# First operand built pair by pair from PSUM between the units of the first block, its load split around the first weights, column sums at two norms only

### Which function is being tuned?

```python
def rms_norm(x, gain):
    xf = x.astype(jnp.float32)
    y = xf * lax.rsqrt(jnp.mean(xf * xf, axis=-1, keepdims=True) + EPS)
    return (y * gain.astype(jnp.float32)).astype(x.dtype)

def hybrid_mixer(xn, w_in, lb, hgrn_onorm, attn_qnorm, attn_knorm, w_out):
    proj = xn @ w_in            # xn: 256 x 2048, w_in: 2048 x 8272
    ...

h = h + hybrid_mixer(rms_norm(h, norm_mix[l]), w_in[l], ...)
```

### What was edited?

- x is loaded in two parts, after the small loads of the gains: its first 512 columns ahead of the first weight chunk, the other 1536 behind it.
- TensorE turns the first two pairs of tiles ahead of the first unit, and the others one by one behind units 0 to 5 of the first block. ScalarE makes the high part straight from PSUM, VectorE copies the pair into `hT` and makes the low part, also from PSUM. Unit u waits for pair u.
- ScalarE makes units 0 and 1 of the weights behind the second pair, and one more unit behind each pair after it; the squares come after that, each followed by one more unit, and go to `proj`. The first norm's sums and root move from the first block to the middle of the second.
- All four blocks of the first product are written out.
- The column sums are made at the first norm and at the one ahead of `cmp_kv`; the three others (ahead of `cross_q`, `up0` and `pool_qm`) leave them out.

```diff
@@ -143,6 +143,7 @@
         evacuated = sem("evacuated")
         gains_in = sem("gains_in")
         tokens_in = sem("tokens_in")
+        tokens_rest_in = sem("tokens_rest_in")
         misc_in = sem("misc_in")
         out_stored = sem("out_stored")
         consts_ready = sem("consts_ready")
@@ -367,8 +368,11 @@
         GATED_FIRST = (3, 0, 1, 2)
         BESIDE_MEM0 = units_of("pool_in")[:16]
 
+        FIRST_COLS = 512
         LEAD = 4
         LEAD_FROM = (0, 0, 0, 1, 2, 2, 3, 4, 4)
+
+        FIRST_LEAD_FROM = (0, 0, 2, 3, 4, 5, 6, 7, 8)
 
         ROPED = 2
         HID = ("cmp_hid_k", "cmp_hid_v")
@@ -402,8 +406,6 @@
             x_rows = a["x"].rearrange("a (h p) n -> p (a h) n", p=P)
             mem_rows = a["mem"].rearrange("a (h p) n -> p (a h) n", p=P)
             mem2_rows = a["mem_2"].rearrange("a (h p) n -> p (a h) n", p=P)
-            sp.dma_start(tokens, x_rows).then_inc(tokens_in, 16)
-
             row = 0
             def gain(name, rows, view, slot):
                 nonlocal row
@@ -422,6 +424,7 @@
                 gain(name, 1, a[name], 1)
             row = 0
             gain("cmp_pe_2", 64, a["cmp_pe_2"].rearrange("i l d -> (i l) d"), 2)
+            sp.dma_start(tokens[:, :, 0:FIRST_COLS], x_rows[:, :, 0:FIRST_COLS]).then_inc(tokens_in, 16)
             def stream(name, source):
 
                 g = PLAN[name]
@@ -434,6 +437,8 @@
                             sp.wait_ge(low_ready, need + more)
                         dst = ring[:, j, 0:g.rows * g.width].rearrange("p (k n) -> p k n", k=g.rows)
                         sp.dma_start(dst, source(n, j)).then_inc(landed[j], 16)
+                        if g.b0 == 0 and isinstance(n, int) and n == 0 and j == 0:
+                            sp.dma_start(tokens[:, :, FIRST_COLS:D], x_rows[:, :, FIRST_COLS:D]).then_inc(tokens_rest_in, 16)
 
                 peel = g.blocks if g.blocks < 3 or name == "out0" else int(g.b0 == 0)
                 for n in range(peel):
@@ -717,18 +722,18 @@
                 turned[0] += 1
 
             pe.wait_ge(tokens_in, 16)
-            for n in range(KT // 2):
+            for n in range(2):
                 turn_row(n)
 
             normed = [0]
 
-            def norm_sum(squares=scratch):
+            def norm_sum(squares=scratch, columns=False):
 
                 pe.wait_ge(norm_folded, normed[0] + 1)
                 for k in range(4):
-                    pe.matmul(bank[4][:, 0:T], ones[:, :], squares[:, k * T:k * T + T], start=(k == 0),
-                              stop=(k == 3), skip_group_check=True)
-                for h in range(TH):
+                    mm = pe.matmul(bank[4][:, 0:T], ones[:, :], squares[:, k * T:k * T + T], start=(k == 0),
+                                   stop=(k == 3), skip_group_check=True)
+                for h in range(TH if columns else 0):
                     for k in range(4):
                         t = k * T + h * P
                         mm = pe.matmul(bank[4][:, T + 2 * h:T + 2 * h + 2], squares[:, t:t + P], ones[:, 0:2],
@@ -824,7 +829,19 @@
                         pe.wait_ge(evacuated, PLAN["nsa_qm"].g0 + 1)
                     attend_step(which, which[0] + n)
 
-            product("hgrn_qf", features_unit, operand, made=x_made["mix"], sums=norm_sum)
+            g = PLAN["hgrn_qf"]
+            for n in range(4):
+                group_free(g.g0 + n)
+                for u in range(8):
+                    if n == 0:
+                        pe.wait_ge(rows_kept, u + 1)
+                    if n == 1 and u == 4:
+                        norm_sum(pair_tile(16, 16), columns=True)
+                    features_unit(g, g.b0 + n, u, pair_of(g.g0 + n), operand, 4 * (u // 2), KT)
+                    if n == 0 and u == 0:
+                        pe.wait_ge(tokens_rest_in, 16)
+                    if n == 0 and u < 6:
+                        turn_row(u + 2)
             product("hgrn_v", tokens_unit, operand)
 
             def hgrn_step(s, more):
@@ -1005,7 +1022,7 @@
             product("out0", features_unit, lambda kt: operand(4 * GATED_FIRST[kt // 4] + kt % 4), made=x_made["pool_y"])
 
 
-            product("cmp_kv", features_unit, operand, made=x_made["kv"], sums=norm_sum)
+            product("cmp_kv", features_unit, operand, made=x_made["kv"], sums=lambda: norm_sum(columns=True))
             swaps = [0]
 
             def swap_halves(x, width):
@@ -1175,19 +1192,21 @@
                 then(act.activation(out, mean_of, ACT.Ln, scale=1.0 / n, bias=eps_col[:, 0:1]))
                 return act.activation(out, out, ACT.Exp, scale=-0.5)
 
-            def norm_squared(name=None, squares=scratch):
+            def flat_h(t):
+                return hT[:, t:t + 4, :].rearrange("p a t -> p (a t)")
+
+            def norm_squared(name, squares=scratch):
 
                 for c in range(4):
-                    if name:
-                        act.wait_ge(evacuated, PLAN[name].g0 + c + 1)
-                    act.activation(squares[:, c * 1024:c * 1024 + 1024],
-                                   hT[:, 4 * c:4 * c + 4, :].rearrange("p a t -> p (a t)"), ACT.Square)\
+                    act.wait_ge(evacuated, PLAN[name].g0 + c + 1)
+                    act.activation(squares[:, c * 1024:c * 1024 + 1024], flat_h(4 * c), ACT.Square)\
                        .then_inc(norm_squares, 1)
 
-            def root():
-
+            def root(columns=False):
+
+                n = T + 2 * TH if columns else T
                 act.wait_ge(norm_sums, normed[0] + 1)
-                inverse_root(scale_all[:, :], bank[4][:, 0:T + 2 * TH], D).then_inc(norm_root, 1)
+                inverse_root(scale_all[:, 0:n], bank[4][:, 0:n], D).then_inc(norm_root, 1)
                 normed[0] += 1
 
             def row_squares(n):
@@ -1227,9 +1246,9 @@
                            .then_inc(head_root, 1)
                     high(len(steps[BATCH]))
 
-            turned = [KT // 2]
-
-            def rows_high_parts(cols):
+            turned = [0]
+
+            def rows_high_parts(cols, lead=LEAD_FROM):
 
                 for n in range(KT // 2):
                     m = turned[0]
@@ -1240,7 +1259,7 @@
                                               scale=gains[:, 0, cols.start + t:cols.start + t + 1])
                     last.then_inc(rows_high, 1)
                     turned[0] += 1
-                    high(LEAD_FROM[n + 1] - LEAD_FROM[n])
+                    high(lead[n + 1] - lead[n])
 
             def exps(n):
                 it = items[n]
@@ -1280,13 +1299,18 @@
                         for t in (36, 40, 44):
                             act.activation(pair_tile(t, 4), pair_tile(t, 4), ACT.Silu).then_inc(silu_ready, 1)
 
-            high(UNITS)
-            act.wait_ge(rows_kept, 8)
-            norm_squared()
+            act.wait_ge(gains_ready, 1)
+            rows_high_parts(G_MIX, FIRST_LEAD_FROM)
+            for c in range(4):
+                act.wait_ge(rows_kept, 2 * c + 2)
+                act.activation(pair_tile(16 + 4 * c, 4), flat_h(4 * c), ACT.Square).then_inc(norm_squares, 1)
+                high(1)
 
             act.wait_ge(hg_dve, 1)
             act.activation(lower[:, 0:8], lower[:, 8:16], ACT.Sigmoid).then_inc(hg_act, 1)
-            high_parts("hgrn_qf", root)
+            high(4)
+            root(columns=True)
+            high(20)
             high_parts("hgrn_v")
             act.wait_ge(evacuated, PLAN["hgrn_v"].g0)
             for hg in range(4):
@@ -1301,8 +1325,10 @@
                     if s != len(LEVELS):
                         act.wait_ge(hg_exp, exps_before(hg, s) + 1)
                         act.activation(hg_decay, hg_decay, ACT.Exp).then_inc(hg_exp, 1)
-                    if s < 8:
+                    if s < 7:
                         high(2)
+                    else:
+                        high(1)
             high_parts("idx_tail")
             act.wait_ge(evacuated, PLAN["gate_q_k"].g0 + 2)
             for t in (16, 20):
@@ -1380,7 +1406,7 @@
 
 
             norm_squared("out0")
-            high_parts("cmp_kv", root)
+            high_parts("cmp_kv", lambda: root(columns=True))
             high_parts("sel_k")
             act.wait_ge(rope_angle, 1)
             act.activation(rope_s[:, :], rope_s[:, :], ACT.Sin).then_inc(rope_sin, 1)
@@ -1627,21 +1653,15 @@
 
             turned = [0]
 
-            def keep_rows():
-
-                for n in range(KT // 2):
-                    m = turned[0]
-                    dve.wait_ge(rows_turned, m + 1)
-                    dve.tensor_copy(flat(hT, 2 * n, 2), bank[5 + m % 3][:, :]).then_inc(rows_kept, 1)
-                    turned[0] += 1
-
-            def operand_rows(name, cols):
+            def operand_rows(name, cols, keep_h=False):
 
                 for n in range(KT // 2):
                     m = turned[0]
                     srcs = [(2 * n + c, bank[5 + m % 3][:, c * T:c * T + T],
```

(10 more changed lines are left out.)

### What did one profiled run look like?

How to read it: one execution, slowest core, us unless ns; L and a number is a source line. 1 busy time by engine, 2 the same in 40 slices (tenths; PEclk the granted TensorE clock), 3 DMA queues, 4 the chain that set the end, 5 groups by cost and what they waited for, 6 DMA issues and landing times. The chain is left out here.

```text
span 2506.5 us, 41868 instructions
## 1 busy us (share of the span) xinstructions
PE 2365.7 (94%) x16709; PEld 2209.4 (88%) x16709; DVE 967.2 (39%) x1434; ACT 1048.0 (42%) x1328; POOL 2067.3 (82%) x1940
## 2 busy tenths in 40 slices
PE   6999998989998899999999999999999998999998
PEld 6989997768997799899898899999999987989876
DVE  5026664553252344022031031632735455245442
ACT  3344445554335333333333333444333334344543
POOL 6988886766785679999999998788997897866576
PEclk9999999999998999999999999999999999999999
DMA  5654444353453445656555655454465456533343
GB/s 180 193 169 149 146 142 126 118 185 118 153 167 118 134 136 185 200 176 194 188 182 189 197 171 182 156 181 156 137 203 168 152 185 190 166 121 118 118 133 119
DMA packets 206872, 401.15 MB, mean 160 GB/s; under 512 B 10498, under 2 KB 20996, under 8 KB 205828
## 3 DMA queue, kind: packets, MB, share of 16 engines
q1 hardware_dynamic: 206724, 399.04, 49.5%
HBM read 396.92 MB, written 2.10 MB: 159 GB/s over the span
## 5 line engine op out<-in xcount | busy, mean ns | idle before, releaser
L594 POOL TENSOR_TENSOR w_low<-ring,w_high 128x512 fp32r<-128x512 f32 (+3 forms) x1872 | 2057.6, 1131 | 416.8 <-ACT w_high L1143 401.6
L1143 ACT ACTIVATE w_high<-ring 128x1024 fp32r<-128x1024 f32 (+2 forms) x760 | 786.8, 1039 | 1325.8 <-PE bank L627 1301.6
L627 PE MATMUL bank<-x_high,w_high 128*128 128x256 f32 x3972 | 1154.6, 291 | 59.7 <-issue 19.7
L627 PE MATMUL bank<-x_low,w_high 128*128 128x256 f32 x3972 | 1136.4, 286 | 0.0
L627 PE MATMUL bank<-x_high,w_low 128*128 128x256 f32 x3972 | 1136.1, 286 | 0.0
L627 PEld LDWEIGHTS bank<-x_high,w_high 128*128 128x128 f32 x3972 | 772.5, 194 | 77.7 <-issue 43.4
L627 PEld LDWEIGHTS bank<-x_low,w_high 128*128 128x128 f32 x3972 | 773.0, 195 | 2.6 <-issue 2.2
L627 PEld LDWEIGHTS bank<-x_high,w_low 128*128 128x128 f32 x3972 | 772.0, 194 | 0.1
L627 PE MATMUL bank<-w_high,hidden 128*128 128x512 f32 x768 | 236.5, 389 | 0.0
L627 PE MATMUL bank<-w_high,x_high 128*128 128x512 f32 x416 | 171.1, 411 | 15.5 <-DVE proj L1664 5.9
L627 PEld LDWEIGHTS bank<-w_high,hidden 128*128 128x128 f32 x768 | 144.0, 188 | 29.7
(11 more groups left out here) (287 smaller groups left out, 1977.8 us busy)
## 6 DMA issues: line engine op xcount, KB each, us to landing
ring<-in_w_in SPq DMA_DIRECT2D x64, 1024.0 KB, 5.5
ring<-in_w_up SPq DMA_DIRECT2D x64, 1024.0 KB, 5.3
ring<-in_w_down SPq DMA_DIRECT2D x64, 1024.0 KB, 5.1
ring<-in_w_out SPq DMA_DIRECT2D x48, 1024.0 KB, 5.1
ring<-in_a_w_in SPq DMA_DIRECT2D x32, 1024.0 KB, 5.1
ring<-in_b_w_in SPq DMA_DIRECT2D x32, 1024.0 KB, 5.2
ring<-in_w_kv SPq DMA_DIRECT2D x24, 1024.0 KB, 5.2
ring<-in_w_mem_kv SPq DMA_DIRECT2D x16, 1024.0 KB, 5.1
```

The source lines that it names most:

```text
L594: last = pool.tensor_tensor(w_low[:, u % UNITS, part], ring[:, u // 2, first:first + n], w_high[:, u % UNITS, part], ALU.subtract)
L627: mm = pe.matmul(out, lhs, rhs, start=start and n == 0, stop=stop and n == 2, skip_group_check=True)
L1143: act.activation(w_high[:, u % UNITS, 0:n], ring[:, u // 2, r0 * g.width:r0 * g.width + n], ACT.Copy)\
```

### What were the times without the change?

| | before |
|---|---|
| median of 3 runs | 2509.72 us (2509.21 to 2511.16) |
| the profiled execution | 2508.24 us |
| its span in the profile | 2506.5 us |
| TensorE (PE) busy | 2365.7 us, 94% |
| its weight loads (PEld) | 2209.4 us, 88% |
| VectorE (DVE) busy | 967.2 us, 39% |
| ScalarE (ACT) busy | 1048.0 us, 42% |
| GpSimd (POOL) busy | 2067.3 us, 82% |

### Faster or slower?

New time over old: 0.9978, so close to no change.

| | before | after |
|---|---|---|
| median | 2509.26 us (2504.44 to 2511.68, 12 runs) | 2503.51 us (2501.33 to 2506.04, 12 runs) |
| profiled execution's span | 2506.5 us | 2499.6 us |
| PE busy | 2365.7 us | 2356.3 us |
| DVE busy | 967.2 us | 935.3 us |

The ratio is 0.9978, with a 95% interval of 0.9970 to 0.9987: 5.75 us less. In the kernel after, L632 is the line of the products (L627 before), L599 the low parts of the weights (L594), L1160 their high parts (L1143), L719 the transposes (L714), and L734 and L739 the sums along the free dimension and the column sums (L729 and L734).

A forecast was written before the change was run, and what follows sets the result against it. TensorE, 94% of the span busy, was taken to bound the kernel. From 2509.7 us, 5.1 us for column sums and 0.5 us net for the start were taken off, giving 2504.1 us, range 2498.0 to 2510.5 us.

The forecast's parts named there:

- Column sums are on the path, 1.7 us at each of three norms, 5.1 us in all: At the three norms that drop them: column sums take 1.7 us each on the busy TensorE, 5.1 us saved.
- The wait of 9.50 us for the operand goes, and the product starts 9.1 us earlier, at 18.2 us: Start of the first product: TensorE's wait for VectorE's low tiles goes; start near 18.2 instead of 27.28 us.
- Six transposes of a pair between units cost 3.6 us: First block: six pairs turned between units on TensorE, some 0.6 us each, 3.6 us given back.
- Each unit waits 0.8 us for a chain of pair, high part and low part, 5 us in all: First block: 4.7 us chain against about 3.5 us of TensorE's work, some 0.8 us stall per unit, 5 us in six.
- The stall stops with the first block: First product: stalls were counted for six units only, 5 us; no later stall was in the sum.
- The first block saves about 0.5 us net, give or take 3: First block: the earlier start less transposes and stalls leaves about 0.5 us saved, give or take 3.
- The way to the other side, half the clock through the whole first block, 2514 us: First block: stalls keep TensorE at half clock, seven units at 5.1 instead of 2.9 us; slower by over 0.2%: chance 0.07.

### Why was the prediction right?

The prediction was 2504.1 us and the measured median 2503.51. The main cause is what it named: the column sums that three norms no longer make. With these left out of the kernel before, and nothing else changed, it took 2503.98 us beside 2510.9 (ratio 0.9974, interval 0.9963 to 0.9985), as large a gain as the whole change gave (0.9978). The new way to build the first operand, with the column sums kept, took 2510.1 us (0.9995, interval 0.9985 to 1.0005): no gain that can be told from none.

That the forecast came within 0.6 us is in part luck. It added 5.1 us for the column sums and 0.5 us for the new start. In the traces the start lost 0.5 us, and some 1.7 us more than the column sums' share came between the norms ahead of `cross_q` and `up0`, where one stretch at half clock (granted clock 0.50) is missing. The prediction had neither, and the two offset each other in part. In the steps below, a unit is the half chunk of weights that TensorE uses in 24 matmuls, and a pair is two tiles of the operand.

- **Column sums are on the path, 1.7 us at each of three norms, 5.1 us in all.** Right. TensorE idles on neither side of them, with or without the column sums, and goes straight to the next product. From the root ahead of `up0` to that ahead of `pool_qm` the kernel before needs 736.48 us, the one without sums 734.82, 1.66 us less. At the norm ahead of `cross_q` ScalarE's high parts on either side of it come 1.69 us closer together (16.76 us apart instead of 18.45).
- **The wait of 9.50 us for the operand goes, and the product starts 9.1 us earlier, at 18.2 us.** The step was mis-sized: it started at 19.57 us, 7.71 us earlier. Two things were left out, some 0.5 and 0.8 us of the 1.4 us. ScalarE makes the first four high tiles ahead of the weights, and its function table, 1.28 us, is loaded only when the first of them may run; with the table loaded at the start of the kernel the product began at 19.05 us. In that kernel ScalarE then waited for the first chunk of weights until 15.28 us, where the prediction had 14.5. The Trainium skill, page "ScalarE: Activation LUTs", section "What ACT_TABLE_LOAD costs", has 1283 ns for one load; this trace agrees, with 1.28 us.
- **Six transposes of a pair between units cost 3.6 us.** Too much. The 0.6 us was taken from the transposes ahead of the first product, 5.71 us for 32, which makes 0.71 us for four; these start 0.21 us apart up to 15.5 us. Between units the four start 0.11 us apart, and a unit starts 0.47 us behind the last matmul of the one before where 0.12 us is usual: 0.35 us each, 2.1 us in all.
- **Each unit waits 0.8 us for a chain of pair, high part and low part, 5 us in all.** The chain is right; the size per unit and the pattern are not. The prediction's own terms, 4.7 us for the chain against 3.5 us of TensorE's work, leave 1.2 us and not 0.8, which would be 7 us in six units and a first block 1.7 us slower instead of 0.5 us faster. TensorE waits some 1.5 us ahead of the third, fifth and seventh unit, 0.5 us ahead of the eighth and hardly ahead of the others, because the pair for the next unit is turned ahead of the wait and its chain runs during it. That this makes 5.0 us as forecast is luck. With one tuple changed, so that ScalarE splits two units of weights ahead of the pairs, the waits ahead of the third to the eighth unit went, the ninth unit started 4.76 us earlier, and the kernel took 2499.04 us (0.9949, interval 0.9933 to 0.9966).
- **The stall stops with the first block.** This was implied, and missed. TensorE waits another 1.6 us ahead of the 10th and 11th unit. VectorE folds the squares there, in three operations, and three operations of GpSimd beside them take 2.25 to 2.29 us where the others take 1.3 us. A unit needs two, so the 10th takes GpSimd 4.5 us and the 11th 3.5 us, more than TensorE's 2.9 us. Before, three operations beside the fold took 2.23 to 2.27 us too, but the first of them was GpSimd's work for the seventh unit while TensorE used the fourth; now it is the work for the 10th while TensorE uses the eighth. No run took the fold away. In the six traces it starts at different times, though (38.55 us before, 50.77 us after, 47.01 us with the weights split ahead), and the three slow operations stand beside it each time. By the Trainium skill, page "SBUF — State Buffer", section "SBUF: two separate sides", VectorE and GpSimd share one pair of ports, and of a VectorE operation with two inputs from SBUF and a GpSimd operation that reads SBUF the one that starts first has the pair for its whole length, while the other waits. The trace agrees: beside the fold their operations end in turn, 1.1 to 1.2 us apart.
- **The first block saves about 0.5 us net, give or take 3.** It lost 0.49 us: 7.7 us won at the start and 0.8 us in a shorter stretch at half clock, against 2.1 us of transposes, 5.0 us of stalls, 1.4 us more around the 10th and 11th unit than before, and, by estimate, 0.4 us of slower first matmuls behind the gaps. The start was 1.4 us worse than forecast and the transposes 1.5 us better. The wait around the 10th and 11th unit took away what was left.
- **The way to the other side, half the clock through the whole first block, 2514 us.** It did not come about. With gaps of 1.5 us ahead of every second unit the matmuls still start 0.12 us apart from 23 us on, and the granted clock is 1.00 from 25 to 60 us.

### What carries over to other kernels?

Work on a bound engine that no consumer reads was the sure saving here: 16 small matmuls at a norm were worth all of their 1.7 us, three times. When a wait at the start is taken away by interleaving, write down for each step what may run ahead of it; here the weights' split was tied to the pair although it reads nothing of it, which helped to turn a lead of 7.7 us into nothing, and units made ahead brought the ninth unit 4.8 us forward. The order of work on one engine is a dependence like any other. So is the place of work on an engine off the critical path: with VectorE's fold beside units that GpSimd had only just ahead of TensorE, TensorE waited 1.6 us.

### What did the runs show of the hardware that was not expected?

VectorE's fold and GpSimd's weight split take turns. These are the timelines of the kernel after for the two engines, one operation a line:

```profile
52.34 2.21 DVE L1591 TENSOR_TENSOR proj<-proj 128x1024 f32<-128x1024 f32 x1
53.43 2.25 POOL L599 TENSOR_TENSOR w_low<-ring,w_high 128x512 fp32r<-128x512 f32 x1
54.58 2.18 DVE L1597 TENSOR_TENSOR proj<-proj 128x1024 f32<-128x1024 f32 x1
55.65 2.26 POOL L599 TENSOR_TENSOR w_low<-ring,w_high 128x512 fp32r<-128x512 f32 x1
```

They end at 54.55, 55.68, 56.76 and 57.91 us, each 1.1 to 1.2 us behind the other engine's. Away from the fold, an operation of GpSimd alone takes 1.3 us:

```profile
43.96 1.26 POOL L599 TENSOR_TENSOR w_low<-ring,w_high 128x512 fp32r<-128x512 f32 x1
```

VectorE's low part of an operand shows the same. Made from `hT` in SBUF, as before the change, one operation takes 1.51 us from 34.24 to 38.55 us, while GpSimd splits weights, and 0.48 us around 31 us, while GpSimd idles. Made from PSUM, as after it, it takes 0.47 us also while GpSimd splits weights.

The granted clock of a row may miss a half-clock stretch. In the windows view of the kernel after, from 20 to 25 us, the row has 1.00:

```profile
20.00:25.00 5.00, 5.00 (x33) 5.00 (x33) 0.00 (x0) 0.35 (x1) 1.89 (x2) 1.00 1.05 390
```

The row has 33 matmuls in 5 us. At full rate there are 44 (30 to 35 us of the same kernel). The timeline shows them starting 0.21 us apart up to 22.9 us, as in the earlier trace rows, where the granted clock is 0.50, and 0.12 us apart from then on. So the spacing of like matmuls is the safer reading near the start. With the new start alone the same window has 25 matmuls, and the slow spacing lasts until after the first unit: the same code lost over a microsecond more in that execution.

Half-clock stretches come and go with small shifts of the work. Between the roots ahead of `cross_q` and `up0` the kernels without the column sums gain 3.3 to 3.5 us, though 1.7 us of work was taken out there. In the kernel before, a unit of `mem_k1` runs at half rate for its first part, its matmuls 0.21 us apart up to 787 us and 0.12 us from then on. Two lines of TensorE's timeline, from either part:

```profile
784.41 0.42 PE L627 MATMUL bank<-x_low,w_high 128*128 128x256 f32 x1
...
788.08 0.28 PE L627 MATMUL bank<-x_low,w_high 128*128 128x256 f32 x1
```

The windows view of the kernel before shows this stretch and an earlier one. The numbers are the busy time of PE, PEld, DVE, ACT and POOL, then the granted clock, the DMA share and GB/s:

```profile
765.00:770.00 5.00, 4.83 (x28) 4.86 (x29) 0.89 (x3) 0.39 (x1) 5.00 (x8) 0.66 0.65 210
...
785.00:790.00 5.00, 5.00 (x31) 4.52 (x30) 0.00 (x0) 1.42 (x2) 0.28 (x1) 0.80 0.65 210
```

In the kernel after only the earlier one is there, and the granted clock is 1.00 from 780 to 790 us:

```profile
765.00:770.00 5.00, 5.00 (x36) 5.00 (x36) 0.00 (x0) 1.45 (x3) 4.20 (x7) 0.79 0.54 197
...
785.00:790.00 5.00, 5.00 (x34) 4.05 (x33) 0.00 (x0) 2.23 (x3) 2.82 (x4) 1.00 0.44 172
```

Both traces with all the column sums have two such stretches between 755 and 795 us, and each of the four without them has one. Across the second stretch, between two high parts of ScalarE (780.21 and 788.58 us before, 778.85 and 785.69 us after), the lead grows by 1.53 us, which is most of what came beyond the 1.7 us of the column sums. No run moved the stretch by itself, and with the function table loaded early it is the earlier one of the two that is missing. So it is not shown that the missing column sums took it away, and whether it stays away in every execution is open.
